# A decoder block with a PEER expert layer: two one-hot batches in a row, then whole blocks of 24 products

### What does this kernel compute?

```python
def block(xb):
    q = (xb @ w_q).reshape(TOK_BLOCK, PK_HEADS, 2, D_HALF)
    s = jnp.einsum('thcd,hcnd->thcn', q, subkeys).astype(jnp.float32)
    sv, si = lax.top_k(s, TOPK)
    cand = sv[:, :, 0, :, None] + sv[:, :, 1, None, :]
    cand_idx = si[:, :, 0, :, None] * N_KEYS + si[:, :, 1, None, :]
    top_s, pos = lax.top_k(cand.reshape(TOK_BLOCK, PK_HEADS, TOPK * TOPK), TOPK)
    idx = jnp.take_along_axis(cand_idx.reshape(TOK_BLOCK, PK_HEADS, TOPK * TOPK), pos, axis=-1)
    g = jax.nn.softmax(top_s, axis=-1)
    a = jax.nn.gelu(jnp.einsum('td,thkd->thk', xb, u[idx]).astype(jnp.float32), approximate=False)
    w = (g * a).astype(xb.dtype)
    return jnp.einsum('thk,thkd->td', w, v[idx])
```

### Which lines change?

`FILL` in the constants changes, and nothing else:

```diff
-FILL = (5, 5, 6)
+FILL = (0, 8, 8)
```

### What does the profiler show before the change?

One profiled execution on the slowest core, in us unless ns is written; L12 is line 12 of the kernel. 1 busy time (PEld: TensorE's weight loads), 2 busy tenths in 40 slices (PEclk: granted clock), 3 DMA queues, 4 the chain that ended last, 5 costly groups with the idle time before them and its releaser, 6 DMA issues.

```text
span 1569.0 us, 26040 instructions
## 1 busy us (share of the span) xinstructions
PE 1561.4 (100%) x9638; PEld 1385.2 (88%) x9638; DVE 1254.0 (80%) x2495; ACT 691.6 (44%) x1008; POOL 728.2 (46%) x484
## 2 busy tenths in 40 slices
PE   9999999999999999999999999999999999999998
PEld 9988777888889999999999999999999999888887
DVE  5864565745899899999598888888888888888887
ACT  6223354634334467777433333333333333333334
POOL 4674443434557566654165554445444444322220
PEclk9999999999999999999999999999999999999999
DMA  5232112434224379998999999999999998889994
GB/s 164 94 94 68 60 64 67 154 122 141 81 81 130 122 260 309 334 323 277 308 371 377 341 346 341 344 346 341 348 341 344 345 338 315 310 306 322 331 318 150
DMA packets 151730, 385.44 MB, mean 246 GB/s; under 512 B 11872, under 2 KB 61536, under 8 KB 151520
## 3 DMA queue, kind: packets, MB, share of 16 engines
q1 hardware_dynamic: 59328, 203.13, 36.2%
q0 software_dynamic: 41472, 151.01, 27.3%
q10 hardware_dynamic: 50848, 30.30, 6.5%
HBM read 355.03 MB, written 28.84 MB: 245 GB/s over the span
## 4 chain that ended last, share of the span: by engine, by line
PE 89%; DVE 9%; ACT 1%; DMA 1%; POOL 0%; issue 0%; ACTq 0%; POOLq 0%
PE ps L2145 31%; PE ps L1988 25%; PE ps L1645 6%; PE ps L1708 6%; PE ps L2006 5%; PE ps L1894 3%; DVE hot_w L1529 2%; DVE rows L1468 2%; PE ps L1607 2%; PE ps L1907 1%; PE ps L2131 1%; DVE hot_l L1525 1%; DVE hot_l L1530 1%; DVE hot_l L1526 1%; PE ps L1653 1%; PE ps L2069 1%
## 5 line engine op out<-in xcount | busy, mean ns | idle before, releaser
L1988 PE MATMUL ps<-hThi,uwhi 128*128 128x352 f32 x1024 | 330.4, 326 | 0.0
L1988 PE MATMUL ps<-hTlo,uwhi 128*128 128x352 f32 x1024 | 327.9, 322 | 0.0
L955 ACT ACTIVATE vwhi<-vraw 128x1024 fp32r<-128x1024 f32 x128 | 135.7, 1060 | 330.5 <-PE ps L2145 284.3
L652 POOL DMA_INDIRECT rows<-in_v,gidx x128 | 148.6, 1161 | 267.1 <-DVE acc L1484 250.0
L652 POOL DMA_INDIRECT rows<-in_u,gidx x128 | 180.2, 1408 | 190.4 <-DVE rows L1477 149.1
L909 ACT ACTIVATE uwhi<-uraw 128x1024 fp32r<-128x1024 f32 x127 | 134.9, 1062 | 244.7 <-PE ps L1988 204.7
L1443 DVE TENSOR_TENSOR vwlo<-vraw,vwhi 128x1024 fp32r<-128x1024 f32 x128 | 157.1, 1227 | 101.8 <-ACT vwhi L955 101.4
L1988 PEld LDWEIGHTS ps<-hTlo,uwhi 128*128 128x128 f32 x1024 | 192.6, 188 | 2.9
L1988 PEld LDWEIGHTS ps<-hThi,uwhi 128*128 128x128 f32 x1024 | 192.2, 188 | 3.1 <-issue 0.3
L2145 PE MATMUL ps<-vwhi,awhi 128*128 128x512 f32 x720 | 184.5, 391 | 0.0
L1988 PE MATMUL ps<-hThi,uwlo 128*128 128x352 f32 x1024 | 183.8, 322 | 0.0
(11 more groups left out here) (391 smaller groups left out, 2971.7 us busy)
## 6 DMA issues: line engine op xcount, KB each, us to landing
vraw<-in_v SPq DMA_DIRECT2D x128, 512.0 KB, 5.6
uraw<-in_uT SPq DMA_DIRECT2D x127, 512.0 KB, 5.5
raw<-in_wstream SPq DMA_DIRECT2D x70, 512.0 KB, 3.4
gmat<-gates_dram SPq DMA_DIRECT2D x64, 384.0 KB, 6.2
gates_dram<-piece ACTq DMA_DIRECT2D x11, 2048.0 KB, 15.3
xt<-in_xT SPq DMA_DIRECT2D x8, 264.0 KB, 4.6
acc<-in_x ACTq DMA_DIRECT2D x4, 512.0 KB, 4.2
rows<-in_u,gidx POOLq DMA_INDIRECT x128, 7.2
```

The source lines that it names most:

```text
L652: pool.indirect_dma_start(out=rows[n % SLOTS][:], out_offset=None, in_=u if q < P else v, in_offset=bass.IndirectOffsetOnAxis(ap=gidx[:, q ...
L955: act.activation(vw["hi"][:, m % 2, :], vraw[:, m % 2, :], ACT.Copy).then_inc(S["v_hi"], 1)
L1988: ins = pe.matmul(ps[:, k, 0:UCOLS], u_weights(a, k, far)[:, c * P:(c + 1) * P], hT[b][:, c, P + EXTRA:TOK], start=i == 0, stop=i == len(U ...
```

### How fast was the old version?

| | |
|---|---|
| time, median of 3 runs | 1572.18 us (1571.31 to 1572.63) |
| the profiled execution's own time | 1570.7 us |
| its span | 1569.0 us |
| TensorE busy | 1561.4 us (100%) |
| VectorE busy | 1254.0 us (80%) |
| ScalarE busy | 691.6 us (44%) |
| GpSimd busy | 728.2 us (46%) |
| mean granted TensorE clock | 0.999 |
| first and last one-hot product | 556.5 and 743.8 us |

### Faster or slower?

Run time went up by 0.53%.

| | before | after |
|---|---|---|
| time, median of 6 runs each | 1571.62 us (1570.85 to 1572.63) | 1579.86 us (1579.43 to 1580.80) |
| ratio, 95% interval | | 1.0053 (1.0043 to 1.0063) |
| the profiled execution's own time, its span | 1570.7, 1569.0 us | 1579.76, 1578.0 us |
| TensorE busy | 1561.4 us | 1562.9 us |
| VectorE busy | 1254.0 us | 1260.9 us |

The kernel is slower by 8.2 us. TensorE's work is the same; it now has holes. Nearly all of the difference lies between the first and the last one-hot product: 187.3 us before, 195.7 us after, 8.4 us more; the spans of the two profiled executions differ by 9.0, and 0.6 of that was there when the stage began (556.5 and 557.1).

The account below looks back on a forecast made before the run. TensorE was taken to bound the one-hot stage, VectorE close behind. +2.0 us for batch 34, -0.24 for three saved switches and -0.6 absorbed gave about +1 us: 1573.2 us, range 1571.0 to 1575.8.

Parts of the forecast that it names:

- TensorE bounds the stage, VectorE is close behind it.: One-hot stage, 540 to 760 us: TensorE waits only 0.6 us in all; VectorE, writing the one-hot operands, is close behind.
- A switch saved in each of 14 groups, 0.09 us each, 1.2 us in all.: One-hot stage: one switch from one-hot to u products removed per group, about 0.09 us each, 1.2 us for 14.
- the three switches behind batch 34: Switches from one-hot to u products saved after batch 34, second of its group: -0.24 us in the forecast's sum.
- The second batch is needed 2.5 us sooner, which at batch 34 holds TensorE by 2 us.: One-hot stage: second batch needed 15 x 0.16 + 0.09 = 2.5 us sooner; batch 34's lead was 0.5 us, so +2.0 us.
- VectorE itself is not held: One-hot stage: VectorE waited for TensorE only 0.6 us; buffers come free no later, perhaps giving back some tenths.
- so the delay is paid about once, not once per group: One-hot stage: after the delay of about 2 us at batch 34, TensorE runs later and VectorE's leads are longer.
- The wait of 0.6 us at the end of the stage absorbs that much.: End of the one-hot stage: TensorE waited 0.6 us for VectorE anyway, so -0.6 us of the delay is absorbed.
- The strongest way to the other side: VectorE's long row operation moves or shortens, second batches are ready, 1.2 us of switches come off: 1571.0 us, within 0.2%.
- Slower by over 0.2%: Whole kernel: the outcome of a time over 0.2% above the time before, given a chance of 0.09.

### Why was the prediction wrong?

The prediction was 1573.2 us, within 0.2% of the time before, in a range of 1571.0 to 1575.8; measured were 1579.86 us. The direction of the sum was right, its size was not: +1 us was forecast, +8.2 measured.

**The main cause.** The change makes TensorE wait for the second one-hot batch of a group. That puts its u blocks later against VectorE's work, with them ScalarE's high parts of the next blocks, and with them GpSimd's splits, which make the low parts. Seven splits in the stage then start 0.2 to 0.7 us ahead of a row operation of VectorE (the product with a gathered row, 1.21 us when nothing meets it) and hold it until they end. Before the change one split did so; five others began 1.1 to 2.0 us ahead of theirs and held it for only 0.5 to 1.3 us, and one did not meet its row operation at all. The seven row operations take 21.01 us instead of 13.46, all of the stage 7.66 us more than before (52.99 against 45.33 us), VectorE is the engine that TensorE waits for, and the kernel is 8.2 us slower. With the changed order kept and the splits alone moved behind the row operations, the kernel took 1571.1 us, as much as before (ratio 0.9997, 0.9988 to 1.0007). With the old order kept and five such collisions forced, by holding the splits back, it took 1577.9 us (ratio 1.0042). So the collisions are needed for the loss and make most of it alone. That it is TensorE's lateness that makes the splits late is read from the timelines; at two of the seven the high part waited for the load of its u block instead, and what held those loads was not looked into.

**Step by step.**

- *TensorE bounds the stage, VectorE is close behind it.* Right for the kernel before. After the change the chain that ended last runs through VectorE's operations from 582 to 724 us.
- *A switch saved in each of 14 groups, 0.09 us each, 1.2 us in all.* The sign was right, the size a little high. A group without a wait takes 12.02 us before ((724.78 - 556.49) / 14) and 11.95 us after (569.04 - 557.09). That is 0.07 us per group, 1.0 us in all. The forecast's sum credited only the three switches behind batch 34 (0.24 us, 0.27 by its own price), since VectorE's pace up to that batch would swallow the others.
- *The second batch is needed 2.5 us sooner, which at batch 34 holds TensorE by 2 us.* The need was right, the size near, the place wrong, and that the sizes agree is in part luck. In the changed kernel the first wait came 24 batches earlier, at batch 10, behind the row operation that was held for 3.17 us before the change too. With the collisions moved away the 14 groups took 726.72 - 557.27 = 169.5 us, against 14 x 11.95 = 167.3 us without a wait. That is 2.2 us of waiting, in five groups at 0.2 to 0.6 us each; batch 34 was ready at 692.04 us there and did not wait, as its row operation took 1.22 us instead of 2.35. Some row operations were still held in that run, so the 2.2 us are not the price of the earlier need alone. In the changed kernel the 14 groups took 734.37 - 557.09 = 177.3 us, so 10.0 us of waiting. The 7.8 us between the two come with the seven collisions.
- *"VectorE itself is not held", "so the delay is paid about once, not once per group".* This is the step that failed. The forecast looked only at what holds VectorE by a semaphore, TensorE's release of the one-hot buffers, and there it was right: VectorE's waits for TensorE's one-hot products were 0.3 us after, 0.6 before. It took the speed of VectorE as given. But the row operation of 2.35 us that the forecast rested on, which began at 686.72, was itself an operation held by a split. The split stood beside it in the timeline of GpSimd, kernel before, from 685.58 to 687.99 us:

```profile
685.58 2.41 POOL L612 TENSOR_TENSOR uwlo<-uraw,uwhi 128x1024 fp32r<-128x1024 f32 x1 [2.26 <-ACT uwhi L909]
```

  A split waits for ScalarE's high part of the block, and that for TensorE's products (at five of the seven collisions in the changed kernel). So a delay of TensorE came back as a delay of VectorE, and TensorE waited 1.3 to 1.7 us in each of seven groups (by the starts of its products), 10.0 us in all, where about one wait of 2 us was forecast.
- *The wait of 0.6 us at the end of the stage absorbs that much.* Right: it is gone.
- *The strongest way to the other side* was put at 1571.0 us, with VectorE's long row operation falling elsewhere or getting shorter. It was the right object with the wrong sign: that operation came 5.5 us later (692.25), its split came later too, and it took 2.80 us instead of 2.35. Slower by over 0.2% had been given a chance of 0.09; it was 0.5%.

The sum with the measured terms: 2.2 (waits left with the splits moved) + 7.8 (the rest of the waits, with the collisions) - 1.0 (14 switches) - 0.6 (absorbed) = 8.4 us; the stage took 8.4 us more, the kernel 8.2. This is an account of the same traces and no independent test. Without the 7.8 us of the collisions it comes to 0.6 us, and the two orders with their splits moved alike took 1571.1 and 1570.6 us, a difference within the spread of the runs. So the forecast of about +1 us would fit a kernel in which the splits don't follow TensorE.

### What carries over to other kernels?

Where two engines are both busy all the time, reordering the one changes when the others' work falls, so list for each long operation in the trace what runs beside it, and ask whether that moves with the reordered engine. An operation that takes twice its usual time is not noise to be allowed for: find what it stood behind, since it may be the place where the change comes back. Check the name that a profile puts to a wait against the end of that operation: here the copies named for three waits had ended 4.4 us before. If a reordering in a tuned kernel loses time, try the old waits against the new order before giving it up; here one changed wait gave back all of the loss, though no gain over the old order was left.

### What did the runs show of the hardware?

- A row operation of VectorE (two float32 inputs in on-chip memory) that begins while GpSimd subtracts two float32 tiles in on-chip memory ends 1.07 to 1.10 us behind the end of that subtraction, wherever it began: 1.60 us with an overlap of 0.52, 2.80 with 1.72, 3.19 with 2.11, 3.27 with 2.18. Alone it takes 1.21 us, so by these numbers it does not share, it stands until the other is done. In the profile it shows as one long busy operation and not as a wait. The Trainium skill, "SBUF — State Buffer", section "Who interferes with whom", has this rule: VectorE's instructions with two SBUF inputs contend with GpSimd instructions that read SBUF, the shared pair of ports is an exclusive lock, and the order of issue decides which of the two waits. The runs agree where GpSimd came first; no split of this stage began during a row operation, so these rows don't show the other way round.
- VectorE's one-hot operations, which read one tile and one operand in PSUM, are not touched. In the changed kernel a split of 2.43 us began at 610.19, and the one-hot operations beside it start 0.60 us apart, as those of the batch before did with no split beside them (605.83, 606.43, 607.03). The split, then VectorE:

```profile
610.19 2.43 POOL L612 TENSOR_TENSOR uwlo<-uraw,uwhi 128x1024 fp32r<-128x1024 f32 x1 [2.22 <-DVE rows L1468]
...
609.97 0.68 DVE L1525 TENSOR_TENSOR hot_l<-lanes,ps 128x1024 bf16<-128x1024 bf16 x1
610.57 0.68 DVE L1526 TENSOR_TENSOR hot_l<-lanes,ps 128x1024 bf16<-128x1024 bf16 x1
611.17 1.27 DVE L1529 TENSOR_TENSOR hot_w<-hot_l,ps 128x1024 bf16<-128x1024 bf16 x2
612.36 0.68 DVE L1530 TENSOR_TENSOR hot_l<-hot_l,ps 128x1024 bf16<-128x1024 bf16 x1
```

  So a split costs VectorE nothing if it starts right behind a row operation, with 3.0 us of one-hot work ahead, and up to 2.1 us if it starts right ahead of one. The same section of the Trainium skill's "SBUF — State Buffer" says that a VectorE instruction with at most one SBUF input, outside the modes that use both ports, does not contend with GpSimd; these rows agree.
- Whether the order of the change can gain its 1.0 us when no collision is left at all was not tried: in the run with the moved splits the second batch still cost 2.2 us of waiting, and some row operations were still held.
